# Compressed pages loaded by quarter blocks and turned on VectorE

## The edit

Pages are gathered by quarter blocks of 4 rows: four gathers of 128 quarters, the quarter number on the partition group of 32. VectorE then transposes squares of 32x32, so that a turned row lies on partition 32q + j for quarter q; the first MLP weight is loaded in the matching order, by 16 transfers in place of 2. A second page-index table (32 more small transfers) and a second operand buffer are added. TensorE's transposes of pieces, GpSimd's copies and the copies out of PSUM by ScalarE and VectorE are gone, for the prompt too. VectorE turns the four heads of values of sample n+1 at the head of attention n, the four heads of keys of sample n+2 behind it. The products of the keys of n+1 stand at other places in TensorE's order.

```diff
+def turn_blocks(dve, out, rows):
+    return dve.transpose(out.rearrange("p k (b i) -> p b k i", i=32), rows)
...
+def load_quarters(pool, I, blk, name, out, loaded):
+    src = I[name].rearrange("g (m q t) c h d -> (g m q) (t c h d)", q=4, t=4)
+    n = 4 * 2 * BKV * BD
+    for b in range(4):
+        pool.indirect_dma_start(out[:, b * n:(b + 1) * n], None, src,
+                                bass.IndirectOffsetOnAxis(ap=blk[:, b:b + 1], axis=0)).then_inc(loaded, 16)
...
 # prompt stage, SyncE
-                sp.dma_start(S.w1[:, c], I["cmp_w1"][c].rearrange("(k q) d e -> (q d) k e", q=2)).then_inc(E["w_in"], 16)
+                w1 = I["cmp_w1"][c].rearrange("(s q t) (a j) e -> s q j (t a) e", s=2, q=4, a=2)
+                for s in range(2):
+                    for q in range(4):
+                        sp.dma_start(S.w1[q * 32:(q + 1) * 32, c, s * 8:(s + 1) * 8, :], w1[s, q]).then_inc(E["w_in"], 16)
...
+            quarters = I["page_table"].rearrange("n (b i) -> i n b", i=4)
+            for q in range(4):
+                for m in range(PAGE // CST):
+                    sp.dma_start(S.quarters[q * 32 + m:(q + 1) * 32:PAGE // CST, :, :], quarters,
+                                 allow_slow_non_contiguous=True).then_inc(E["page_in"], 16)
...
 # prompt stage, GpSimd, ahead of its loop over the prompt's units
-            pool.wait_ge(E["page_in"], 16 * (PAGE // CST))
+            pool.wait_ge(E["page_in"], 16 * 5 * (PAGE // CST))
...
-            pool.wait_ge(E["xt_tr"], 16)
-            load_blocks(pool, I, S.blk, "cache_kv_cmp", S.stage[:, :], E["rows_in"])
+            pool.wait_ge(E["xt_ok"], 2 * BKV)
+            load_quarters(pool, I, S.blk, "cache_kv_cmp", S.stage[:, :], E["rows_in"])
...
 # sample stage, TensorE
+                pe.wait_ge(E["hid_ok"], n * 2 + 1)
+                fill_in(0, [0, 1])
                 pe.wait_ge(E["hid_ok"], n * 2 + 2)
...
-                if with_next:
-                    turn_pieces(seg, n + 1, 1)
...
-                turn_pieces(both(n), n + 1, 0)
-                attend(both(n), n, True)
+                attend(Fills(n), n, True)
...
 # sample stage, VectorE
+            def turn_rows(m, c, heads, before=None):
+                if before is not None:
+                    dve.wait_ge(E["hid_mm"], before)
+                if c == 0 and heads[0] == 0:
+                    dve.wait_ge(E["rows_in"], m * 64)
+                for h in heads:
+                    turn_blocks(dve, xts[c][:, :, h, :], rows[:, :, :, c * BKV + h, :]).then_inc(E["xt_ok"], 1)
...
                 dve.drain().then_inc(E["qz_ok"], 1)
+                if after:
+                    turn_rows(n + 1, 1, (0, 1, 2, 3), n * 2 + 2)
                 dve.wait_ge(E["out_mm"], n + 1)
...
+                if after > 1:
+                    turn_rows(n + 2, 0, (0, 1, 2, 3), n * 2 + 3)
...
+            turn_rows(1, 0, range(BKV), 1)
+            with dve.Fori(0, NS - 2) as n:
+                attend(Fills(n), n, 2)
+            attend(Fills(NS - 2), NS - 2, 1)
+            attend(Fills(NS - 1), NS - 1, 0)
```

More of the change, by code:

```diff
@@ L1281, in _ @@
             sp.wait_ge(E["outs"], 16 * (3 + 2 + NS))
[L1282 to L1285, removed]
+            src = I["o_cmp_p"].rearrange("o (m q t) c h d -> q (o m) (t c h d)", q=4, t=4)
+            for q in range(4):
+                sp.dma_start(S.stage[q * 32:(q + 1) * 32, 0:4 * 2 * BKV * BD], src[q]).then_inc(E["rows_in"], 16)
             sp.wait_ge(E["g_ok"], 5)
@@ L1299, in _ @@
             sp.wait_ge(E["win_copy"], 16)
[L1300 removed]
+            sp.wait_ge(E["rows_in"], 16 * 4)
         @block.gpsimd
@@ L1549, in _, with compress_pe @@
                 dve.drain().then_inc(E["q_done"], 1)
-def compress_pe(pe, E, it, M, piece, xt, hid, w1, w2, kcv, bank, ident, weights_in=0, between=None):
+def turn_blocks(dve, out, rows):
+    return dve.transpose(out.rearrange("p k (b i) -> p b k i", i=32), rows)
+def compress_pe(pe, E, M, xt, hid, w1, w2, bank, weights_in):
+    n = BKV * (M - 1)
     for c in range(2):
[L1556 to L1570, removed]
+        pe.wait_ge(E["xt_ok"], 4 * c + 4)
         if c == 1:
-            pe.wait_ge(E["hid_ok"], it * 2 + 1)
-        if weights_in and c == 0:
+            pe.wait_ge(E["hid_ok"], 1)
+        else:
             pe.wait_ge(E["w_in"], weights_in)
-        n = BKV * (M - 1)
         for k in range(8):
@@ L1578, in compress_pe @@
                 last = pe.matmul(bank[:, 3, 0:n].rearrange("p (h m) -> p h m", h=BKV), w1[:, c, s * 8 + k, :],
-                                 xt[:, k, :, s:s + M - 1], start=(k == 0 and s == 0), stop=(k == 7 and s == 1))
+                                 xt[:, c, k, :, s:s + M - 1], start=(k == 0 and s == 0), stop=(k == 7 and s == 1))
         last.then_inc(E["hid_mm"], 1)
-    if between:
-        between(2)
-    pe.wait_ge(E["hid_ok"], it * 2 + 2)
+    pe.wait_ge(E["hid_ok"], 2)
     for c in range(2):
@@ L1588, in compress_pe, with compress_act, compress_dve @@
     last.then_inc(E["out_mm"], 1)
-def compress_act(act, E, it, M, xt, hid, b1, ss, bank, eps, between=None):
+def compress_act(act, E, M, hid, b1, ss, bank, eps):
     for c in range(2):
[L1593 to L1601, removed]
+        act.wait_ge(E["hid_mm"], c + 1)
         act.activation(hid[:, c, :, :], bank[:, 3, 0:BKV * (M - 1)].rearrange("p (h m) -> p h m", h=BKV), ACT.Silu,
                        bias=b1[:, c:c + 1]).then_inc(E["hid_ok"], 1)
[L1604 to L1607, removed]
+    act.wait_ge(E["kc_sum"], 1)
     act.activation(ss[0:M - 1, 0:BKV], ss[0:M - 1, 0:BKV], ACT.Sqrt, scale=1.0 / BD, bias=eps[0:M - 1, 0:1]).then_inc(
         E["kc_root"], 1)
-def compress_dve(dve, E, it, M, xt, kcv, ss, tmp, g, C, bank, between=None, last_piece=None):
+def compress_dve(dve, E, M, rows, xt, kcv, ss, tmp, g, C, bank):
     for c in range(2):
[L1614 to L1629, removed]
+        for h in range(BKV):
+            turn_blocks(dve, xt[:, c, :, h, :], rows[:, :, :, c * BKV + h, :]).then_inc(E["xt_ok"], 1)
+    dve.wait_ge(E["out_mm"], 1)
     dve.tensor_copy(kcv[0:M - 1, :], bank[0:M - 1, 4, :])
@@ L1652, in phase_prompt @@
         M = TP // CST
-        rows = S.stage[0:M, :].rearrange("m (c n) -> m c n", c=2 * BKV)
-        n_xt, n_hid = 8 * BKV * M, 2 * BKV * (M - 1)
+        rows = S.stage[:, 0:4 * 2 * BKV * BD].rearrange("p (b t c d) -> p b t c d", b=1, t=4, c=2 * BKV)
+        n_xt, n_hid = 0, 2 * BKV * (M - 1)
         scr = sb("scr", [P, n_xt + n_hid + 4 * BD + P])
-        xt = scr[:, 0:n_xt].rearrange("p (k h m) -> p k h m", k=8, h=BKV)
+        xt = S.spare[:, 0:2 * 8 * BKV * M].rearrange("p (c k h m) -> p c k h m", c=2, k=8, h=BKV)
         hid = scr[:, n_xt:n_xt + n_hid].rearrange("p (c h m) -> p c h m", c=2, h=BKV)
@@ L1755, in _ @@
             pe.transpose(bank[:, 5, 0:2], b1r[:, :], ident[0:2, 0:2]).then_inc(E["b1_tr"], 1)
-            compress_pe(pe, E, 0, M, lambda c, h: rows[:, c * BKV + h, :], xt, hid, S.w1, S.w2, kcv, bank, ident, 80)
+            compress_pe(pe, E, M, xt, hid, S.w1, S.w2, bank, 16 * 19)
             def turn_compressed():
@@ L1889, in _ @@
         def _(dve):
-            compress_dve(dve, E, 0, M, xt, kcv, ss, tmp, S.kg0, C, bank)
+            compress_dve(dve, E, M, rows, xt, kcv, ss, tmp, S.kg0, C, bank)
             dve.wait_ge(E["vcr_zero"], 1)
@@ L1978, in _, with __init__ @@
                     copy_out(u - 3)
-FILLS_ON_ACT = (0, 2, 4, 6, 8, 9, 11, 13, 15, 17, 19, 21, 23, 25, 27, 29)
+KEYS = range(0, 11)
+FILLS = 14
+FILLS_ON_ACT = (0, 1, 3, 5, 7, 9, 11, 13)
 class Fills:
-    def __init__(self, fills, turned, out_a, out_d):
-        self.fills, self.base = fills, (turned, out_a, out_d)
+    def __init__(self, n):
+        self.n = n
     def turned(self, j):
-        return self.base[0] + len([f for f in self.fills if f <= j])
+        return self.n * FILLS + j + 1
     def out_a(self, j):
-        return self.base[1] + len([f for f in self.fills if f <= j and f in FILLS_ON_ACT])
+        return self.n * len(FILLS_ON_ACT) + len([f for f in FILLS_ON_ACT if f <= j])
     def out_d(self, j):
-        return self.base[2] + len([f for f in self.fills if f <= j and f not in FILLS_ON_ACT])
+        return self.n * (FILLS - len(FILLS_ON_ACT)) + len([f for f in range(FILLS) if f <= j and f not in FILLS_ON_ACT])
 def phase_sample(nc, I, S):
@@ L2010, in phase_sample @@
         HW = WIN // 2
-        rows = S.stage[:, :].rearrange("p (a c) -> p a c", a=CST)
-        pieces = sb("pieces", [P, BKV, CST * BD])
+        rows = S.stage[:, :].rearrange("p (b t c d) -> p b t c d", b=4, t=4, c=2 * BKV)
         sel = sb("sel", [P, NPG, KV2])
         winr = sb("winr", [P, TT, KV2])
-        xt = S.spare[:, 0:8 * BKV * M].rearrange("p (k h m) -> p k h m", k=8, h=BKV)
+        n_xt = 8 * BKV * M
+        xts = [S.spare[:, 0:n_xt].rearrange("p (k h m) -> p k h m", k=8, h=BKV),
+               sb("xt1", [P, n_xt])[:, :].rearrange("p (k h m) -> p k h m", k=8, h=BKV)]
         ktw = sb("ktw", [P, 2, WIN])
```

(185 more changed lines are left out.)

53 lines of the change are left out of this document (24 added, 29 removed).

## The computation

```python
def compress(rows, cmp_w1, cmp_b1, cmp_w2, knorm_g):
    L = rows.shape[0]                      # 2048 for a sample, 512 for the prompt
    M = L // CMP_STRIDE                    # blocks of 16 rows: 128, 32
    sub = rows[:M * CMP_STRIDE].reshape(M, CMP_STRIDE, 2, B_KV_HEADS, B_HEAD_DIM)
    first = jnp.einsum('mpchd,cpde->mche', sub, cmp_w1[:, :CMP_STRIDE])
    second = jnp.einsum('mpchd,cpde->mche', sub, cmp_w1[:, CMP_STRIDE:])
    hid = jax.nn.silu(first[:-1] + second[1:] + cmp_b1[None, :, None, :])
    out = jnp.einsum('mche,ced->mchd', hid, cmp_w2)
    end = jnp.arange(M - 1, dtype=jnp.int32) * CMP_STRIDE + (CMP_LEN - 1)
    return rope(rmsnorm(out[:, 0], knorm_g), end), out[:, 1]
...
rows = jnp.concatenate([cache_kv_cmp[page_table[n]].reshape(row_shape), ...], axis=0)
```

## Baseline

| | |
|---|---|
| median time of 3 runs | 2077.66 us (2076.51 to 2080.19) |
| profiled execution's own span | 2075.2 us |
| TensorE busy | 1912.7 us (92%) |
| VectorE busy | 712.8 us (34%) |
| ScalarE busy | 473.6 us (23%) |
| GpSimd busy | 227.0 us (11%) |

### Profiler output for the unedited kernel

One profiled execution on the slowest core, in us unless ns is written; L12 is line 12 of the kernel. 1 busy time (PEld: TensorE's weight loads), 2 busy tenths in 40 slices (PEclk: granted clock), 3 DMA queues, 4 the chain that ended last, 5 costly groups with the idle time before them and its releaser, 6 DMA issues. The chain is left out here.

```text
span 2075.2 us, 26135 instructions
## 1 busy us (share of the span) xinstructions
PE 1912.7 (92%) x9695; PEld 1154.3 (56%) x9695; DVE 712.8 (34%) x1620; ACT 473.6 (23%) x1032; POOL 227.0 (11%) x333
## 2 busy tenths in 40 slices
PE   5779999999999999997989999789889999999878
PEld 3345645564655565456864448655555555555467
DVE  3213232323242423240121314167652444444332
ACT  1311211211131112110011011246442333333310
POOL 0000100010001000100000000024352112111000
PEclk8879999999999999998999999779899999999989
DMA  9942561355135422635121236500024444443431
GB/s 299 387 155 72 201 215 43 120 180 187 43 143 183 162 80 106 229 116 219 41 81 41 81 59 245 169 26 2 1 79 186 177 179 173 182 178 123 138 88 43
DMA packets 119388, 281.79 MB, mean 136 GB/s; under 512 B 33320, under 2 KB 41966, under 8 KB 115543
## 3 DMA queue, kind: packets, MB, share of 16 engines
q1 hardware_dynamic: 101100, 170.57, 24.7%
q0 software_dynamic: 12928, 109.54, 13.2%
q10 hardware_dynamic: 5268, 0.36, 0.3%
HBM read 227.79 MB, written 60.86 MB: 139 GB/s over the span
## 5 line engine op out<-in xcount | busy, mean ns | idle before, releaser
L2187 PE MATMUL sample_bank<-area 128*128 128x508 f32 x512 | 234.3, 600 | 4.8 <-DVE area L2428 4.8
L1080 DVE SCALAR_TENSOR_TENSOR mlstm_cring<-mlstm_cring,mlstm_cur_old,mlstm_bank 128x512 f32<-128x512 f32 x128 | 87.1, 743 | 223.4 <-PE mlstm_bank L842 223.4
L2187 PEld LDWEIGHTS sample_bank<-area 128*128 128x128 f32 x512 | 92.0, 190 | 106.6 <-issue 98.7
L1368 PE MATMUL proj_bank<-stage,area 128*128 128x512 f32 x320 | 142.4, 603 | 6.3 <-ACT area L1445 6.3
L760 PE MATMUL mlstm_bank<-h,stage 128*128 128x272 f32 x512 | 126.7, 411 | 15.4 <-issue 10.9
L760 PEld LDWEIGHTS mlstm_bank<-h,stage 128*128 128x128 f32 x512 | 102.0, 200 | 39.3 <-issue 12.6
L815 PE MATMUL mlstm_bank<-h,stage 128*128 128x272 f32 x512 | 121.2, 395 | 0.0
L826 PE MATMUL mlstm_bank<-stage,h 128*128 128x512 f32 x256 | 114.1, 599 | 0.0
L815 PEld LDWEIGHTS mlstm_bank<-h,stage 128*128 128x128 f32 x512 | 96.0, 190 | 27.9 <-issue 9.1
L777 PE MATMUL mlstm_bank<-stage,h 128*128 128x512 f32 x256 | 110.9, 594 | 0.0
L1368 PEld LDWEIGHTS proj_bank<-stage,area 128*128 128x128 f32 x320 | 60.9, 193 | 87.5 <-issue 85.9
(11 more groups left out here) (513 smaller groups left out, 2709.1 us busy)
## 6 DMA issues: line engine op xcount, KB each, us to landing
stage<-in_a_w_in SPq DMA_DIRECT2D x16, 2048.0 KB, 8.9
mlstm_cring<-in_state_C SPq DMA_DIRECT2D x32, 1024.0 KB, 5.5
o_Cs<-mlstm_cring POOLq DMA_DIRECT2D x32, 1024.0 KB, 4.7
stage<-in_a_ada_w SPq DMA_DIRECT2D x4, 2048.0 KB, 12.6
sample_winr<-in_cache_kv_win SPq DMA_DIRECT2D x8, 1024.0 KB, 5.3
o_win_s<-in_cache_kv_win SPq DMA_DIRECT2D x1, 8128.0 KB
stage<-in_w_kv SPq DMA_DIRECT2D x3, 2048.0 KB, 7.7
act_scratch<-mlstm_szt POOLq DMA_DIRECT2D x4, 1088.0 KB, 8.3
```

What stands on the lines that cost most here:

```text
L1080: dve.scalar_tensor_tensor(c, c, cur_old[:, n:n + 1], bank[:, b_big("outer", n * KH + k), :], ALU.mult, ALU.add).then_inc(E["c_new"], 1)
L1368: last = pe.matmul(o, h[:, k, a * P:(a + 1) * P], w[:, k, :], start=(k == 0), stop=(k == KD - 1))
L2187: t = pe.matmul(out, S.w1[:, c, o * 8 + k, :], xt[:, k, :, o:o + M - 1], start=(k == 0 and o == 0), stop=(k == 7 and o == 1))
```

## On the chip

New time over old: 0.9778, so faster.

The change took 2031.88 us, the median of four runs (2030.99 to 2033.92), beside 2077.68 us for the kernel before; the ratio is 0.9778, with a 95% interval of 0.9764 to 0.9792.

What follows compares the result with a forecast made beforehand. TensorE was taken to set the sample stage's pace; -49 us there and +29 us in the prompt stage, where GpSimd stalls, made about -20 us net, so 2060 us was predicted, range 2035 to 2092 us.

Steps and rivals of the forecast that it cites:

- the size, 20 us: Whole kernel: net gain of about 20 us, from -49 us in the sample stage and +29 us in the prompt stage.
- The sample loop, forecast at -49 us: Sample stage: about 56 us of TensorE transposes go, 7 us is charged for later compressed keys, sum -49 us.
- 56 us of transposes: TensorE, sample loop: two transpose stretches of 3.99 and 3.97 us go, seven times over, about 56 us.
- the later compressed keys: Sample loop: four turns ahead of attention delay the compressed keys' copy, charged 1 us a sample, 7 in all.
- The turn of 1024 columns on VectorE: Sample stage: eight such turns a sample, estimated at 1.2 us each from other VectorE records, 4.9 us for four.
- The prompt stage, forecast at +29 us: Prompt stage: 27 us of stall plus 3 for split weight transfers, less 1 for the prompt's own turns: +29 us.
- The stall: Prompt stage: GpSimd waits for 32 more transfers and issues four gathers before scaling the first probabilities, charged at 27 us.
- the 28.5 us reckoned from the first eight: SyncE, prompt stage: eight page-table transfers take 7.12 us to issue, so 32 more of the same size about 28.5 us.
- +3 and -1 us: Prompt stage: 3 us more for the 16 split weight transfers, 1 us taken back for the prompt's own turns.
- Sample 0, forecast at 0: Sample 0: saved turns, about 8 us, are lost again because sample 1's pages must land before VectorE goes on.
- The slow side: Sample loop: turns at half the assumed rate leave TensorE waiting some 8 us a sample; chance of slower 0.24.
- The 2105 us: Whole kernel: time if turns run at half rate, the transposes' gain being gone and the prompt stall left.

## Looking back

### Why the prediction was wrong

**What happened.** The kernel gained 46 us because TensorE sets the pace of the sample stage and 64 of its transposes a sample left its order, while VectorE did the same turning in time in which TensorE had other work. With TensorE's transposes put back alone, unread and with no copies, the time went from 2031.9 to 2078.5 us, that of the kernel before, and the sample period from 44.8 to 51.8 us (52.4 before). The direction and this mechanism were forecast; the size, 20 us, was less than half. Of the 26 us between forecast and result, 19 are in the prompt stage (a loss of 29 us forecast, 9.8 us measured) and 8 in the sample stage (a gain of 49 us forecast, 57.3 us measured), most of these at sample 0; the untouched projection took 1.6 us the other way.

**The sample loop, forecast at -49 us: the right mechanism, its sum close partly by luck.** The prediction took 56 us of transposes off and charged 1 us a sample for the later compressed keys. The trace has -52.8 us over seven samples and 0.36 us of wait a sample; 2.9 us are lost at the last sample, which waits longer for its selected pages. No term of the sum held that loss; the keys, charged at 7 us and costing 2.5, happened to make up for it. The turn of 1024 columns on VectorE, for which the trace before had no record, was estimated at 1.2 us and took 1.21. By the Trainium skill (Vector Engine (DVE) Microarchitecture Reference, section "The reshape front-end and per-opcode configuration") a transpose is pipelined "to sustain one element per cycle per lane"; the trace agrees as far as it shows a rate, with 1.05 ns a column between the forms of 256 (407 ns) and 1024 columns (1212 ns).

**The prompt stage, forecast at +29 us: the step that failed.** The stall was seen rightly: GpSimd waits for 32 more small transfers and issues four gathers before it may scale the first probabilities. But it was charged at 27 us, from the end of today's gather at 1340.8 us, as if the probabilities were waiting there. They were not: in the kernel before GpSimd stood idle for 11.7 us after its gather and scaled first at 1352.5, when the softmax chain had brought its factor (its timeline before):

```profile
1352.53 0.87 POOL L1747 TENSOR_SCALAR x<-x,prompt_coef,gnat 128x128 f32<-128x128 f32 x2 [11.74 <-DVE prompt_coef L1953]
```

That idle time absorbed the head of the delay. The 32 transfers also took 21.8 us to issue in place of the 28.5 us reckoned from the first eight. TensorE's wait was 12.5 us, and the whole stretch from the end of the projection to the last prompt product cost 9.8 us (0.5 + 9.3). In these 0.5 us are the split weight transfers and the prompt's own turns, for which the sum had +3 and -1 us. With the wait for the page table and the gathers moved behind the twentieth unit of GpSimd's loop TensorE's wait was gone and the kernel took 2019.5 us, 12.4 us less; its profile has 10.05 us of that in the prompt attention. About 3 us of the wait came back within the stage. TensorE's granted clock there (as a share of full speed), in slices of 16 us counted from the first prompt scores, is one candidate: the third and fourth slice before stand at 0.82 and 1.00, those at the same units of the change (its fourth and fifth) at 0.99 and 1.00, and the lowest later slice is 0.50 before and 0.71 after. That this is all of the 3 us was not tested.

**Sample 0, forecast at 0: also off.** The prediction gave the saved turns of sample 0 back, since sample 1's pages must land before VectorE goes on. VectorE did wait 20.7 us for them, but TensorE waited only 0.36 us for the turns behind them, because the products of sample 0 kept it busy meanwhile, 15.9 us for the keys and 13.8 us for the values. The stretch gained 7.4 us.

**The slow side.** The prediction's way to lose was a turn at half its speed, at some 8 us a sample. With every turn from sample 1 on done twice the kernel took 2088.4 us, 56.5 us more than the change, and the sample period was 8.0 us longer. So the price a sample was right, but in its sum only, and by luck: not two waits of some 4 us made it up, but 3.8 us of wait behind an attention, 1.2 us more at the compressed keys and 3.0 us of slower work of TensorE at a granted clock of 0.91 to 0.97 in place of 1.00. The 2105 us that the prediction gave for this case held the oversized prompt stall as well. The condition did not come true; the room is thin, 0.8 us behind an attention and 0.5 us ahead of one.

### What to carry to other kernels

Work taken off the engine that sets the pace is worth nearly its whole time (here 7.6 of 8.0 us a sample) if the engine that takes it over does it where nobody waits for it, and a look at the ends of the new work (here 0.8 and 0.5 us of room) tells whether it fits. A delay is to be counted from the moment at which the waiting engine's input exists, not from the moment at which the delayed engine was free before; idle time between the two absorbs it. An engine that issues gathers for a later stage at the head of its program stalls the present one; with the same gathers spread into its loop this kernel gained another 12 us by the medians, 10 of them in the stage that had been held up.

### What the runs showed of the hardware

VectorE transposed 1024 float32 columns in squares of 32x32 in 1.21 us, and four times that in a row in 4.62 us, with source and destination both strided. The Trainium skill (VectorE: DVE Perf Modes, section "Rules for kernel authors") sends a 128x128 transpose to TensorE if PSUM will do as its target, and one within 32x32 to VectorE; here the choice of the page layout in the load turned the first kind into the second, and the trace shows the gain on the loaded engine: TensorE was busy for 44.3 in place of 51.8 us a sample period.

SyncE issued the first eight small transfers (128 elements of 4 bytes each) in 1.01 us each and the 32 after them, with as many elements, in 0.68 us each; why was not looked into.

A wait of 3.82 us on TensorE cost more than itself: in the kernel with doubled turns the eight products behind it took 5.37 us, with a mean granted clock of 0.67 between the two levels of 1.2 and 2.4 GHz, where they take 3.57 us in the change without the wait, at a granted clock of 1.00; at two other boundaries with the same wait they took 6.45 and 6.61 us. Over the seven samples the mean granted clock was 0.94 in place of 1.00.
